# First feed-forward cut into parts of 6, 8 and 8 tiles, with the block products moved one group earlier

### Which function is being tuned?

```python
x = layer_norm(ALPHA * x + 0.5 * swiglu(x, ffn1_w_gate, ffn1_w_up, ffn1_w_down), ln1_g, ln1_b)
... # three token mixers, gates, output projection, layer norm
x = layer_norm(ALPHA * x + 0.5 * swiglu(x, ffn2_w_gate, ffn2_w_up, ffn2_w_down), ln3_g, ln3_b)

def swiglu(x, w_gate, w_up, w_down):
    return (silu(x @ w_gate) * (x @ w_up)) @ w_down     # 1024 -> 2816 -> 1024, float32
```

### What does the change do?

The first feed-forward block takes the parts of the second, 6, 8 and 8 tiles, in both layers. Its first part has one plain group and then two crossed groups, and its last part four plain groups, so that there are five plain and six crossed groups as before. The turned inputs and the weight sums of the first crossed group are made in the order that the second block uses, with the first tile's hidden product in between; the hidden product of the second tile comes behind them. The wait for the kernels of the next stage, which are copied out of PSUM, moves from ahead of the last down products to ahead of the fourth plain group.

```diff
-OUT_STEPS = [(1, 2), (3, 4), (5, 6), (7,), (), ()]
-TAKE_WITH = {(0, 0): (), (0, 1): (), (1, 0): (0, 1), (1, 1): (2, 3, 4, 5), (2, 0): (6, 7), (2, 1): ()}
+OUT_STEPS = [(1, 2), (3, 4), (5, 6), (7,), (), (), (), ()]
+TAKE_WITH = {(0, 0): (), (0, 1): (), (1, 0): (0, 1), (1, 1): (2, 3, 4, 5), (2, 0): (6, 7), (2, 1): (), (3, 0): (), (3, 1): ()}
...
-PARTS_OF = [[(0, 8), (8, 8), (16, 6)], [(0, 6), (6, 8), (14, 8)]]
+PARTS_OF = [[(0, 6), (6, 8), (14, 8)]] * 2
 LAST = 2
-FIRST_CROSSED = 2
+FIRST_CROSSED = 1
...
# TensorE, regular_group
                     pe.wait_ge(silu_done, n0 + q * 2 + (j + 1))
+                    if turned and (q, j) == (3, 0):
+                        pe.wait_ge(k_taken, l * 4 + 4)
...
# TensorE, ffn
                     pe.wait_ge(silu_done, n0 + (nf + 1))
-                    if w == 0 and part == LAST:
-                        pe.wait_ge(k_taken, l * 4 + 4)
...
# ScalarE, first_group
                     c = GROUPS_AT[w, 0, 0]
-                    if w:
-                        round_turned(0)
-                        round_turned(1)
+                    round_turned(0)
+                    round_turned(1)
                     act.wait_ge(chunk_done, done_at(l, c))
                     silu(0, pair(0, sp), 1.0)
                     round_at(l, c + 1)
                     act.wait_ge(chunk_done, done_at(l, c + 2))
                     silu(1, pair(2, sp), 1.0)
                     round_at(l, c + 2)
-                    if w == 0:
-                        round_turned(0)
-                        round_turned(1)
                     round_turned(2)
                     round_turned(3)
                     round_at(l, c + 3)
...
# VectorE, first_groups
                     turn_inputs()
-                    if w:
-                        turned_rest(0)
-                        add_weights(FFN2_UNIT, (0, 1))
-                        turned_rest(1)
-                        hidden(0, 0, c + 1, 1)
-                        add_weights(FFN2_UNIT, (2,))
-                        turned_rest(2)
-                        add_weights(FFN2_UNIT, (3,))
-                        turned_rest(3)
-                        return
+                    m = FFN2_UNIT if w else 0
+                    turned_rest(0)
+                    add_weights(m, (0, 1))
+                    turned_rest(1)
                     hidden(0, 0, c + 1, 1)
-                    hidden(0, 1, c + 3, 3)
-                    for k in range(4):
-                        turned_rest(k)
-                    add_weights(0)
-                    hidden(0, 2, c + 5, 1)
-                    hidden(0, 3, c + 7, 3)
+                    add_weights(m, (2,))
+                    turned_rest(2)
+                    add_weights(m, (3,))
+                    turned_rest(3)
+                    if w == 0:
+                        hidden(0, 1, c + 3, 3)
```

### What does the profiler show before the change?

One profiled execution on the slowest core, in us unless ns is written; L12 is line 12 of the kernel. 1 busy time (PEld: TensorE's weight loads), 2 busy tenths in 40 slices (PEclk: granted clock), 3 DMA queues, 4 the chain that ended last, 5 costly groups with the idle time before them and its releaser, 6 DMA issues.

```text
span 2514.5 us, 50617 instructions
## 1 busy us (share of the span) xinstructions
PE 2482.0 (99%) x19900; PEld 2363.9 (94%) x19900; DVE 1523.2 (61%) x2678; ACT 1050.8 (42%) x1918; POOL 1343.0 (53%) x840
## 2 busy tenths in 40 slices
PE   9999999999999999999999999999999999999997
PEld 9999999998899999999999999999977788989897
DVE  7556956975453484535575569579844535935356
ACT  3555234235532243636345552342355322546363
POOL 4767435422244456858557674355222444769582
PEclk9999999999999999999999999999999999999998
DMA  5424323422233323333234243234322333334332
GB/s 146 135 68 109 89 77 95 111 79 68 59 80 89 101 77 101 102 101 102 83 90 135 68 106 92 77 94 112 82 65 58 87 94 97 85 101 119 86 104 79
DMA packets 479751, 232.61 MB, mean 93 GB/s; under 512 B 58960, under 2 KB 479056, under 8 KB 479536
## 3 DMA queue, kind: packets, MB, share of 16 engines
q1 hardware_dynamic: 460288, 220.53, 32.8%
q10 hardware_dynamic: 19248, 9.08, 1.5%
HBM read 220.79 MB, written 4.26 MB: 90 GB/s over the span
## 4 chain that ended last, share of the span: by engine, by line
PE 90%; DVE 3%; issue 2%; POOL 1%; ACT 1%; DMA 1%; ACTq 0%; POOLq 0%; DVEq 0%; SPq 0%
PE ps L749 54%; PE ps L894 24%; PE ps L869 3%; PE ps L781 2%; PE ps L1218 1%; POOL w_lo L670 1%; PE ps L1257 1%; PE ps L1222 1%; PE ps L1233 1%; ACT ln_in L1389 0%; ACT x_hi L1389 0%; PE ps L1140 0%; PE ps L1130 0%; DVE ln_in L1948 0%; PE ps L1235 0%
## 5 line engine op out<-in xcount | busy, mean ns | idle before, releaser
L670 POOL TENSOR_TENSOR w_lo<-w_raw,w_hi 128x1024 fp32r<-128x1024 f32 (+3 forms) x348 | 731.6, 2112 | 885.1 <-ACT w_hi L1389 884.8
L1389 ACT ACTIVATE w_hi<-w_raw 128x1024 fp32r<-128x1024 f32 (+3 forms) x348 | 315.6, 911 | 558.4 <-PE ps L749 248.7
L749 PE MATMUL ps<-x_hi,w_hi 128*128 128x264 f32 (+2 forms) x1904 | 290.0, 301 | 0.3 <-ACT w_hi L1389 0.2
L749 PE MATMUL ps<-x_hi,w_lo 128*128 128x264 f32 (+2 forms) x1904 | 280.4, 296 | 0.6 <-POOL w_lo L670 0.6
L749 PE MATMUL ps<-x_lo,w_hi 128*128 128x264 f32 (+2 forms) x1904 | 280.2, 296 | 0.0
L749 PEld LDWEIGHTS ps<-x_hi,w_hi 128*128 128x128 f32 x1904 | 253.7, 189 | 13.6 <-ACT w_hi L1389 0.7
L670 POOL TENSOR_TENSOR w_lo<-w_pair,w_hi 128x512 fp32r<-128x512 f32 x186 | 246.6, 1340 | 30.9 <-ACT w_hi L1389 30.9
L749 PEld LDWEIGHTS ps<-x_hi,w_lo 128*128 128x128 f32 x1904 | 252.4, 188 | 10.3 <-POOL w_lo L670 1.3
L749 PEld LDWEIGHTS ps<-x_lo,w_hi 128*128 128x128 f32 x1904 | 252.4, 188 | 9.1
L670 POOL TENSOR_TENSOR w_lo<-w_sum,w_hi 128x512 fp32r<-128x512 f32 x155 | 202.7, 1320 | 90.7 <-ACT w_hi L1389 89.1
L749 PE MATMUL ps<-hid_hi,w_hi 128*128 128x264 f32 (+1 forms) x1040 | 162.0, 300 | 0.5 <-DVE ln_in L1877 0.3
(11 more groups left out here) (350 smaller groups left out, 4904.2 us busy)
## 6 DMA issues: line engine op xcount, KB each, us to landing
w_raw<-in_w_in SPq DMA_DIRECT2D x82, 512.0 KB, 3.9
w_pair<-in_ffn_w_gate SPq DMA_DIRECT2D x64, 512.0 KB, 5.2
w_raw<-in_ffn_w_down SPq DMA_DIRECT2D x64, 512.0 KB, 4.1
w_pair<-in_ffn_w_up SPq DMA_DIRECT2D x60, 512.0 KB, 5.2
w_raw<-in_ffn_w_up SPq DMA_DIRECT2D x28, 512.0 KB, 3.8
w_raw<-in_ffn_w_gate SPq DMA_DIRECT2D x24, 512.0 KB, 3.8
w_raw<-in_ffn_w_down SPq DMA_DIRECT2D x32, 384.0 KB, 3.4
w_raw<-in_w_o SPq DMA_DIRECT2D x16, 512.0 KB, 3.8
```

The costliest lines, as they stand in the source:

```text
L670: pool.tensor_tensor(held(w_lo, c), src, held(w_hi, c).bitcast(f32), ALU.subtract).then_inc(w_split, 1)
L749: ins = nc.tensor.matmul(dst, wk, x[:, k0 + k, tokens], start=first and k == 0 and n == 0, stop=last and k == n_tiles - 1 and n == 2)
L1389: return nc.scalar.activation(out, in_, f, **kw)
```

### How long did it take before?

| | before |
|---|---|
| median of 3 runs | 2514.32 us |
| lowest, highest | 2513.38, 2516.89 us |
| the profiled execution's own time | 2516.44 us |
| span of its profile | 2514.5 us |
| TensorE (PE) busy | 2482.0 us (99%) |
| VectorE (DVE) busy | 1523.2 us (61%) |
| GpSimd (POOL) busy | 1343.0 us (53%) |
| ScalarE (ACT) busy | 1050.8 us (42%) |
| mean granted TensorE clock | 0.996 |

### What did the forecast say?

TensorE was taken to bound the kernel (2482.0 of 2514.5 us busy). Losses of 6.6 and 8.4 us, 15 together, less some microseconds for slowed operations and 1 to 2 for the layer norm, net about +12: 2526 us, range 2517 to 2536.

### Faster or slower?

The edit cost 0.61% of the run time.

| | before | after |
|---|---|---|
| median | 2514.12 us (4 runs) | 2529.66 us (4 runs) |
| lowest, highest | 2513.38, 2516.89 | 2528.95, 2531.88 |
| ratio after / before | | 1.0061, 95% interval [1.0049, 1.0073] |
| span of the profile | 2514.5 us | 2528.0 us |

The change costs 15.5 us.

What follows compares the result with a forecast made beforehand.

Steps and rivals of the forecast that it cites:

- TensorE is full, its work stays, so any wait at the new place is lost time: Whole kernel: TensorE is busy 2482.0 of 2514.5 us and keeps its work, so nothing later gives a loss back.
- The sixth form can start at 50.7 us in layer 0 and 1310.6 in layer 1, 6.6 and 8.4 us late: First crossed group: VectorE's preparation delays the sixth form from 44.1 and 1302.2 us at the latest, losing 6.6 and 8.4 us.
- The slowed operations of that stretch may not recur, so take some microseconds off: Preparation length taken from the second feed-forward: it includes slowed operations, so the loss may be some microseconds smaller.
- the sum: First crossed groups of both layers: the losses of 6.6 and 8.4 us added, 15 us together.
- the discount: Taken off the 15 us: some microseconds for slowed operations that may not recur, 1 to 2 us for the layer norm.
- A longer last part covers the layer norm better, 1 to 2 us: Last part of the block: being longer, it covers the layer norm a little better, worth 1 to 2 us at most.

### Why was the prediction right, and where its sizes were off?

**The main cause.** The first crossed group needs turned inputs, their low halves (the rests) and weight sums from VectorE. Before, a second plain group of 23 us stood between the first group and the crossed ones; the change took it away, and TensorE waits in the first crossed group of both layers. Its first product is done in seven half-size ones, the forms, of 12 matmuls each. In layer 0 TensorE waits 2.6 us ahead of the fourth form for a weight sum, and 2.1 us ahead of the sixth for a combining step (VectorE adds up results of the forms) that stands behind the second hidden product in VectorE's program; in layer 1 it waits 3.3 and 1.2 us there, and 0.95 and 1.3 us more for a subtraction and a copy. Over both layers the sixth forms start 15.4 us late; the kernel's time rose by 15.5. With the four operations left out that make the rests in each layer, and all the sizes of the parts kept, the kernel took 2515.71 us beside 2512.03 for the one before (ratio 1.0012, against 1.0061 for the change).

**"TensorE is full, its work stays, so any wait at the new place is lost time": right.** It has 19900 matmuls in both traces, and the kernel went from 2514.12 to 2529.66 us.

**"The sixth form can start at 50.7 us in layer 0 and 1310.6 in layer 1, 6.6 and 8.4 us late": right within 0.6 us**, counted from the end of the plain group. It started 13.98 us behind it in layer 0 (forecast 14.5) and 15.91 in layer 1 (forecast 16.3; 1314.81 by the clock of a kernel already 4.8 us behind). Five forms of 1.45 us take 7.25, so 6.7 and 8.7 us were lost. The way was to take the length of the same sequence from the second feed-forward block, where it already ran, instead of adding up the operations' shortest times. That this length fitted so well is in part luck, as the next point shows.

**"The slowed operations of that stretch may not recur, so take some microseconds off": half right, and the size that was off.** This and the 1 to 2 us for the layer norm took the 15 us of the sum down to a forecast of 12; the time rose by 15.5. In the second feed-forward block, from the last turned input to the last rest (15.2 us), VectorE's operations took 5.4 us more than their undisturbed lengths (1.26 us for a rest, 0.69 for a weight sum, 0.71 for each operation of the hidden product). Rows of the kernel before:

```profile
927.11 2.78 DVE L2031 TENSOR_TENSOR w_sum<-w_sum,w_pair 128x512 f32<-128x512 f32 x1
929.92 2.23 DVE L2015 SCALAR_TENSOR_TENSOR turned_lo<-turned_raw,turned_hi 128x1056 fp32r<-128x1056 f32 x1
...
936.32 1.78 DVE L2031 TENSOR_TENSOR w_sum<-w_sum,w_pair 128x512 f32<-128x512 f32 x1
```

At the new place half of that recurred, 2.7 us in each layer: a rest took 2.22 us, and the weight sum that the fourth form waits for 1.75, both while GpSimd was subtracting. But in place of the other half VectorE stood idle for 1.83 us, waiting for ScalarE, which it doesn't do in the second block; so the stretch took 14.3 us, and the discount was all but used up by a wait that the sum didn't have. The first hidden product, with an operand in PSUM, took 0.71 us an operation beside GpSimd too. The Trainium skill, page "SBUF — State Buffer", section "Who interferes with whom", has a VectorE instruction with two SBUF inputs contend with a GpSimd instruction that reads SBUF, and not one with at most one SBUF input outside the two-port modes; these rows agree. How much of the slowdown came differed between the two places, as what GpSimd did beside VectorE did: 5.4 us in the second block, 2.7 at the new place.

**Not in the sum: the clock.** Behind the waits of 2.6, 2.1 and 3.3 us the matmuls ran at half the rate for 3 to 5 us (rows of four 0.88 us apart instead of 0.48; mean granted clock 0.62 and 0.63 in the two stretches of layer 0, a mix of the levels 1.2 and 2.4 GHz, and 0.50, the lower level, from 1307.9 to 1312.5 us in layer 1). The Trainium skill, page "TensorE: Matmul & The Clock Gate", section "What's actually happening", has these two rates as the states that one sees, the lower one when TensorE has been idle; the rows agree. Ahead of the sixth form this cost nothing, because VectorE set that start: with short dummy matmuls in the waits the clock stayed full and the form still started at 50.20 us, beside 50.11 without them. Behind it, it cost 1.5 us in layer 0. The kernel with the dummies as a whole wasn't faster (2532.76 us beside 2514.53 for the one before, ratio 1.0067 [1.0051, 1.0084]), so a gain in the total is not shown.

**Not in the sum: what follows.** A 6-tile down product lasts 4.3 us, and one waited 1.25 us for VectorE, which was held by weight sums slowed to 2.2 and 2.4 us; the up half of the crossed group in layer 1 waited 1.3 us.

**"A longer last part covers the layer norm better, 1 to 2 us": right in kind.** The 1.0 us wait ahead of the layer norm's last products is gone in both layers, 2 us together, and too little to bring the time back. Added up, 15.4 us ahead of the sixth forms, 1.5 for the clock, 1.25 and 1.3 for the later waits, less 2.0 here, make 17.4; by TensorE's timelines the first blocks of the two layers lost 8.3 and 9.2 us. The medians differ by 2 us less, which is explained only in part: the profiled execution of before lost 3.5 us behind the first block of layer 0, in code that the change doesn't touch. So the sum's 15 us stands so near the measured 15.5 in part because what it left out roughly cancelled.

**Where the loss could have been halved.** VectorE stood idle for 1.83 us in the middle of the preparation, and the second hidden product, ready at that time, stood behind it. With that product moved into the spot, and nothing else, the kernel took 2520.4 us beside 2512.03 (ratio 1.0032 [1.0020, 1.0045]); the second wait and the slowed matmuls behind it were gone. The first wait stayed. By the program this wait, too, is in part one of order: the fourth form waits for the fourth weight sum, which only the seventh form uses. Its own weights come from the third sum, and the last rest that it reads was done at 41.53 us in the changed kernel, 1.7 us before it started. No run left this wait out. With the hidden product moved, VectorE's second combining step ended at 46.86 us and the sixth form started at 47.52, so leaving it out as well could have given no more than some 0.7 us in layer 0 (an estimate).

### What carries over to other kernels?

When a group of work is moved forward, price the preparation that used to hide in front of it as a serial chain: from the last input it needs, through every operation in the engine's own order, to the one that TensorE waits for. If the same sequence runs elsewhere in the kernel, its length there is a good first estimate, but go through it row by row: which slow rows recur depends on what the other engine does at the new place, and a changed order of an engine ahead of it can put in a wait that the old place doesn't have. In an in-order engine's list, look first for an operation that is ready during an idle spot and stands behind it.

### What did the runs show of the hardware that was not expected?

Behind waits of 2.1 and 2.6 us came stretches at the lower clock, half of the full one; behind the wait of 1.2 us in layer 1 came none. A dummy matmul of 128 float32 columns is two entries of 0.11 us in the trace, 0.22 us in all, twice what I had read from the rows of such fillers in the trace before.
